# Compression weights loaded and used ahead of the query weights, and ScalarE's bank copy one step later

### Which function is being tuned?

```python
h = rmsnorm(x, attn_norm_g[l])
proj = h @ w_in[l]
q, k_c, v_c, k_s, v_s, k_w, v_w, nsa_gate, rwkv_in, gate_a, gate_b = jnp.split(proj, IN_SPLITS, axis=-1)
...
def compress_blocks(kv, pe, w1, w2):        # kv (B,S,G,dh) -> (B,n_cmp,G,dh)
    chunks = kv.reshape(b, s // CMP_STRIDE, CMP_STRIDE, g, dh)
    blocks = jnp.concatenate([chunks[:, i:i + n_cmp] for i in range(CMP_SPAN)], axis=2)
    blocks = blocks + pe[None, None, :, None, :]
    flat = blocks.transpose(0, 1, 3, 2, 4).reshape(b, n_cmp, g, CMP_BLOCK * dh)
    return jax.nn.gelu(flat @ w1) @ w2
...
q = rmsnorm(q.reshape(b, s, G, R, dh), q_norm_g) * (dh ** -0.5)
kc = rmsnorm(compress_blocks(k_c, cmp_pe_k, cmp_w1_k, cmp_w2_k), k_norm_g)
vc = compress_blocks(v_c, cmp_pe_v, cmp_w1_v, cmp_w2_v)
...
def rwkv7_mixer(p_in, mu, ...):             # p_in = rwkv_in
    shifted = jnp.pad(p_in, ((0, 0), (1, 0), (0, 0)))[:, :-1]
    xl = p_in + (shifted - p_in) * mu
```

### What does the change do?

The first layers of the compression networks are issued by TensorE ahead of the first query projection instead of behind it. The load of their second weight matrix is issued ahead of the load of the query weights, so that the two swap their buffers in the ring of three. ScalarE's copy of an RWKV projection out of its bank comes after four side steps, where it came after three; the total of side steps stays the same, and the copy now stands in the same step as the first two matmuls of the next projection.

```diff
@@ nsa_tensor
-    def first_layers():
-        b, before = K.take("banks", "nsa", "hidden")
-        v1 = [K.place["weights", "nsa w1", j][:, :].rearrange("p (m n) -> p m n", m=16) for j in range(2)]
-        wj = [M.win[:, j, :, :, :].rearrange("p g n m -> p (g n) m") for j in range(2)]
-        pe.wait_ge(before, at("nsa", "window pad"), [at("weights", "nsa w1", j) for j in range(2)], at("nsa", "window", 1, NG - 1))
-        for k in range(CB // 2):
-            for j in range(2):
-                i = pe.matmul(b[j * DH:(j + 1) * DH, 0:CHID], wj[j][:, :, k], v1[j][:, k, :], start=(k == 0), stop=(k == CB // 2 - 1))
-        i.then_inc(*done(S_.pe, "nsa", "hidden", frees=[("weights", "nsa w1", j) for j in range(2)]))
+    b, before = K.take("banks", "nsa", "hidden")
+    v1 = [K.place["weights", "nsa w1", j][:, :].rearrange("p (m n) -> p m n", m=16) for j in range(2)]
+    wj = [M.win[:, j, :, :, :].rearrange("p g n m -> p (g n) m") for j in range(2)]
+    pe.wait_ge(before, at("nsa", "window pad"), [at("weights", "nsa w1", j) for j in range(2)], at("nsa", "window", 1, NG - 1))
+    for k in range(CB // 2):
+        for j in range(2):
+            i = pe.matmul(b[j * DH:(j + 1) * DH, 0:CHID], wj[j][:, :, k], v1[j][:, k, :], start=(k == 0), stop=(k == CB // 2 - 1))
+    i.then_inc(*done(S_.pe, "nsa", "hidden", frees=[("weights", "nsa w1", j) for j in range(2)]))
...
-        if r == 0:
-            first_layers()
@@ nsa_sync
+    load_first_layer(1)
...
     load(("weights", "nsa q"), q_parts)
-    load_first_layer(1)
@@ rwkv_project_scalar
     for q in which:
-        for _ in range(KD // 2 - 1):
+        for _ in range(KD // 2):
             yield
         act.wait_ge(at("rw mixed", q), at("rw mix", q - 3) if q >= 3 else at("rw p1 zero"))
         act.activation(K.p1[q % 3][:, 1:S + 1], K.place.get(("rw mixed", q), K.banks[0])[:, :], ACT.Copy).then_inc(
             *done(M.S.act, "rw raw", q, frees=[("rw mixed", q)]))
-        yield
```

### What did one profiled run look like?

How to read it: one execution, slowest core, us unless ns; L and a number is a source line. 1 busy time by engine, 2 the same in 40 slices (tenths; PEclk the granted TensorE clock), 3 DMA queues, 4 the chain that set the end, 5 groups by cost and what they waited for, 6 DMA issues and landing times.

```text
span 1746.1 us, 24943 instructions
## 1 busy us (share of the span) xinstructions
PE 1656.5 (95%) x10357; PEld 1067.2 (61%) x10359; DVE 752.6 (43%) x1468; ACT 541.5 (31%) x957; POOL 91.0 (5%) x103
## 2 busy tenths in 40 slices
PE   7989998799999998999999999899999959999997
PEld 5547555389856687888888886343744843333333
DVE  1135344663532335654654541394434542222225
ACT  1253233522331224542542422541433311111111
POOL 0000000000000000100100100000000020000003
PEclk9988998899999999999999999899999979999999
DMA  7630130010214151223223043101040469999976
GB/s 238 150 92 1 37 133 1 1 51 4 90 59 145 60 195 59 99 83 112 98 80 102 20 146 103 48 2 49 1 145 1 160 249 345 392 392 377 378 277 241
DMA packets 126937, 227.60 MB, mean 130 GB/s; under 512 B 26253, under 2 KB 79127, under 8 KB 122729
## 3 DMA queue, kind: packets, MB, share of 16 engines
q1 hardware_dynamic: 115068, 203.24, 33.2%
q0 software_dynamic: 5728, 12.63, 2.0%
q10 hardware_dynamic: 6028, 10.14, 1.6%
HBM read 266.84 MB, written 21.01 MB: 165 GB/s over the span
## 4 chain that ended last, share of the span: by engine, by line
PE 90%; DVE 4%; ACT 3%; issue 1%; DMA 1%; ACTq 1%; DVEq 0%; POOLq 0%
PE bank L382 18%; PE bank L387 10%; PE bank L389 10%; PE bank L388 10%; PE bank L3362 10%; PE bank L3385 5%; PE bank L1339 5%; PE bank L654 3%; PE bank L1512 3%; PE bank L631 2%; PE bank L644 2%; PE bank L2833 2%; PE bank L3343 1%; PE bank L1557 1%; PE bank L1454 1%
## 5 line engine op out<-in xcount | busy, mean ns | idle before, releaser
L382 PE MATMUL bank<-hT,w 128*128 128x512 f32 (+4 forms) x640 | 205.2, 479 | 9.6 <-DVE dsa_tmp L534 7.5
L387 PE MATMUL bank<-h_hi,cut 128*128 128x512 f32 x464 | 184.4, 398 | 3.5 <-DVE h_lo L450 3.5
L388 PE MATMUL bank<-h_lo,cut 128*128 128x512 f32 x464 | 181.5, 391 | 0.0
L389 PE MATMUL bank<-h_hi,cut 128*128 128x512 f32 x464 | 181.4, 391 | 0.0
L382 PEld LDWEIGHTS bank<-hT,w 128*128 128x128 f32 (+3 forms) x640 | 98.5, 180 | 107.8 <-issue 95.8
L1999 DVE TENSOR_TENSOR cut<-w,cut 128x1024 fp32r<-128x1024 f32 x94 | 110.6, 1221 | 30.6 <-ACT cut L1992 30.6
L1992 ACT ACTIVATE cut<-w 128x1024 fp32r<-128x1024 f32 x94 | 94.0, 1048 | 68.5 <-PE bank L389 65.0
L1339 PE MATMUL bank<-hT,w 128*128 128x512 f32 x224 | 102.6, 605 | 0.0
L387 PEld LDWEIGHTS bank<-h_hi,cut 128*128 128x128 f32 x464 | 87.7, 189 | 23.2 <-DVE h_lo L450 3.6
L388 PEld LDWEIGHTS bank<-h_lo,cut 128*128 128x128 f32 x464 | 87.6, 189 | 19.6 <-issue 1.7
L389 PEld LDWEIGHTS bank<-h_hi,cut 128*128 128x128 f32 x464 | 87.6, 189 | 18.3
(11 more groups left out here) (553 smaller groups left out, 2627.8 us busy)
## 6 DMA issues: line engine op xcount, KB each, us to landing
wd<-in_w_exp_down SPq DMA_DIRECT2D x48, 1024.0 KB
w<-in_w_exp_gate SPq DMA_DIRECT2D x48, 512.0 KB, 9.2
w<-in_w_exp_up SPq DMA_DIRECT2D x48, 512.0 KB, 10.8
w<-in_w_up SPq DMA_DIRECT2D x22, 1024.0 KB, 7.6
slot_out<-n_h ACTq DMA_DIRECT2D x22, 512.0 KB
w<-in_w_in SPq DMA_DIRECT2D x5, 2048.0 KB, 7.9
w<-in_w_in SPq DMA_DIRECT2D x9, 1024.0 KB, 8.9
w<-in_w_out SPq DMA_DIRECT2D x4, 2048.0 KB, 8.0
```

What stands on the lines that cost most here:

```text
L382: i = pe.matmul(out, lhs(k), rhs(k), start=(k == 0), stop=(k == n - 1))
L387: pe.matmul(out, lhsT[0], rhs[0], start=start, stop=False)
L388: pe.matmul(out, lhsT[0], rhs[1], start=False, stop=False)
L389: return pe.matmul(out, lhsT[1], rhs[0], start=False, stop=stop)
```

### How long did it take before?

| | before |
|---|---|
| median of 3 runs | 1747.92 us |
| lowest to highest | 1744.64 to 1749.38 us |
| profiled execution | 1747.92 us, span 1746.1 us |
| TensorE matmul busy (PE) | 1656.5 us, 95% |
| VectorE busy (DVE) | 752.6 us, 43% |
| ScalarE busy (ACT) | 541.5 us, 31% |
| mean DMA rate | 130 GB/s |
| chain that ended last, by engine | PE 90%, DVE 4%, ACT 3% |
| mean granted clock of TensorE | 0.971 |

### Faster or slower?

New time over old: 1.0165, so slower.

The changed kernel takes 1777.24 us (median of 4, 1771.57 to 1778.25) against 1747.62 us (median of 4): a ratio of 1.0165, 95% interval 1.0139 to 1.0191, so 29.6 us slower. The profiled execution took 1783.25 us, 6 us over the median, with a span of 1781.5 us against 1746.1 us.

What follows compares the result with a forecast made beforehand. The prediction took TensorE to set the pace, its matmuls forming the chain of waits almost without a break. It added 3 us for the query weights and 17 us for the hand-overs, 20 us, giving 1768 us, range 1760 to 1776 us.

Steps and rivals of the forecast that it cites:

- the late copy: RWKV projections: ScalarE's moved copy, behind two exponentials and a copy, frees the bank at 173.0 us; TensorE idles 1.5 us.
- ten hand-overs: Between the eleven RWKV projections: TensorE idles 1.5 us each, about 1.8 us where rows are wider, about 17 us.
- TensorE's wait for the query weights: Before the first query projection: load starts at 69.4 us, lands near 80 us; TensorE waits 2 to 4 us, counted 3.
- other loads would share the DMA engines from 78 us: End of the query load: sharing the DMA engines could make it land a little later than 80 us.
- lost clock: Behind the wait for the query weights: idle TensorE may lose clock, 5 to 8 us on top, outside the sum.
- the 3 us of the forecast: Before the first query projection: TensorE's idle time until the query weights land, counted as 3 us of the sum.

### Why the direction was right and the size was not

The kernel became slower for two reasons, at two places of the program: ScalarE empties too late, ten times, the one PSUM bank that eleven RWKV projections share, and TensorE waits for query weights whose buffer now comes free late. With the late copy alone the kernel took 1767.87 us against 1748.31 us, 19.6 us more; with the swapped loads and the earlier compression layers alone it took 1753.61 us, 5.3 us more. Their sum is 24.9 us against 29.6 us measured for the whole change; the intervals of the three (about 4 us to either side of each) hold the difference of 4.7 us. The forecast was 1768 us with 1776 us as its upper bound, and the time is 1777.24 us: outside.

**The main cause, the late copy: foreseen, its size nearly right.** It costs 19.6 us of the 29.6 us, between 15.7 and 24.8 us. The forecast was ten hand-overs of 1.5 to 1.8 us, 17 us in all, from the end of ScalarE's copy in the step, 0.60 us for the moved copy and 0.1 us of signalling, against the start of the next projection. The trace shows ten waits of 1.20 to 1.89 us, 14.8 us together, all ended by that copy. Each group of matmuls behind a wait also takes 3.70 us where it took 3.49 us, counted from the end of the work before it, some 2 us over the ten, and one of them ran partly at a lower clock, 5.40 us. The whole stretch from the first of these projections to the end of the attention is 18.75 us longer, with or without the load change. What makes it costly is what stands ahead of the copy in ScalarE's program. A kernel in which the copy also comes after four side steps, but one of these is taken ahead of the two exponentials, took 1746.99 us against 1747.72 us, a ratio of 0.9998. Its ScalarE works in the same order as in the kernel before, so it shows that the count of steps is nothing by itself; the price of the order is the 19.6 us of the late copy alone. The Trainium skill, "TensorE: Matmul & The Clock Gate", in the section "Architectural detail: the array is 16× 32×32, not 1× 128×128", says that ScalarE's queue is strictly first in, first out. The trace agrees: the bank was full at 184.6 us, ScalarE idled until 186.1 us, and still the copy ran at 187.71 us, behind two exponentials and another copy.

Before the change ScalarE spent 3.5 to 4.2 us of each hand-over waiting for the projection to end. That looks like waste, and it was free: the exponentials that came next could not start anyway until VectorE had the next scores. Taking the wait away gave ScalarE nothing and TensorE ten waits.

**The step that failed: TensorE's wait for the query weights was sized at 2 to 4 us, and it was 9.7 us.** The mechanism was the right one: the query weights now take the buffer of the gate weights and start at 69 to 72 us instead of 46 us, and the 7.2 us of compression work that cover the load are too short. Its duration, 10.6 us, was taken from a time when the load had the DMA engines to itself. Moved by 23 us it met the 2 MB read of the skewed attention bias, which GpSimd issues at 76 to 78 us. The load then took 16.9 us in the kernel with the swapped loads alone, where ScalarE's copy is put back, and 18.3 us in the changed kernel. With the copy put back and that bias read held until the query weights were in, it took 12.2 us and TensorE waited 3.55 us; with the loads of the RWKV weights, which stand behind it on its own queue, held instead, it took 17.3 us and TensorE waited 8.66 us; with both held 12.2 us and 3.57 us. So a load that meets no bias read costs a wait within the 2 to 4 us of the forecast, and some 5 us come from the bias read. The forecast did say that other loads would share the DMA engines from 78 us, but gave that 1 us in its sum and 2 us at most. The DMA queues of the kernel with the copy put back, 76 to 87 us (packets, MB, share of 16 engines), show who shared:

```profile
DMA packets 4445, 3.47 MB, mean 316 GB/s; under 512 B 3438, under 2 KB 3934, under 8 KB 4444
...
q1 hardware_dynamic: 3919, 1.37, 62.0%
q0 software_dynamic: 525, 2.09, 50.3%
```

Queue q0 is the one that GpSimd issues to. 525 packets of the bias read carry 2.09 MB, 4 KB each; 3438 of the other queue's packets are under 512 bytes, as the query weights are gathered in runs of 256 bytes. The query load had moved 220 GB/s by itself; now most of the 316 GB/s is the bias read's.
**The clock: named, but left out of the sum.** The forecast held 5 to 8 us of lost clock for a possible extra behind the wait for the query weights. It came each time, and smaller. Behind the wait of 9.7 us the granted clock was 0.50 (1.2 GHz), and the first two query projections took 16.1 instead of 14.1 us; with waits of 3.55 to 8.66 us they took 15.4 to 17.0 us. So 1.3 to 2.9 us belonged in the sum.

**What the sum should have been.** By the traces: 3.6 us for the late buffer, 5 to 6 us for the bias read, 2 us of clock, and 19 us for the hand-overs, some 30 us. By the times alone the miss would have no place: the 17 us and the 3 us of the forecast lie within the intervals of the measured 19.6 us and 5.3 us, and 4.7 us more appear only with the two together. The part on the loads is the less certain. At the end of the attention the trace of the kernel with the loads alone is 9.7 us behind, but its timed difference is 5.3 us, with an interval up to 9.3 us. Stretches of lower clock elsewhere, which move between executions of like code by 1 to 2 us, are seen in the traces; whether they explain the rest, or the 4.7 us, was not settled.

### What carries over to other kernels?

A wait on an engine that is not the bottleneck can be what keeps the bottleneck going: before a drain of a shared bank is moved, look at what stands ahead of it in its engine's order, and whether that work could have started any sooner. When a load moves in time, its duration does not move with it: take the new window's traffic from the trace, queue by queue, with the sizes of its packets. And where a ring of buffers is handed out in order, swapping two loads swaps their buffers: the load then starts later by the difference of two release times, here 46 and 69 us, and the price is what the work in between does not cover.

### What did the runs show of the hardware that was not expected?

- A 2 MB load in 256 byte runs (220 GB/s, 12.2 us from its first issue to the first matmul that needs it) took 16.9 us when a 2 MB read in 4 KB packets on another queue began some 7 us after it. A load that stood behind it on its own queue did nothing to it (17.3 us with that one held, against 16.9 us).
- A short wait can cost clock as well. In the changed kernel and in the one with the late copy alone, the projection behind one wait of 1.89 us took 5.40 instead of 3.5 us, in the same hand-over of both kernels. The nine others, 1.20 to 1.88 us long, cost none, and why this one did, no run shows. In the changed kernel the stretch is:

```profile
243.50:249.00 5.50, 5.40 (x10) 2.08 (x10) 1.44 (x2) 0.05 (x1) 0.00 (x0) 0.69 1.12 360
```
